# Loading the first operands in four pieces from two queues, and reordering the first projections

### What is the reference?

```python
xn = _rms_norm(h, norm_mix_g)
proj = xn @ w_in                       # q_a 512, k_a 128, v_a 128, q_r, k_r, v_r, g_r 512 each
attn = _swa_sink_attention(q_a, k_a, v_a, q_norm_g, k_norm_g, attn_sinks)   # q and k are RMS-normed per head
ret = _group_norm_heads(_retention(q_r, k_r, v_r), ret_norm_g) * silu(g_r)
h = h + concat(norm(attn), ret) @ w_out
xf = _rms_norm(h, norm_ffn_g)
for e in range(32):                    # top 4 of 32 experts, dense in weights read
    gu = xf @ w_gate_up[e] + b_gate_up[e]
    h += combine[:, e] * (act(gu) @ w_down[e] + b_down[e])
```

### Which lines change?

The transposed input comes in four pieces instead of two on the queue that SyncE issues to. The gain and the KV weights, in four pieces too, are issued by ScalarE. TensorE first multiplies a tile of ones with itself eight times into bank 6, which nobody reads. Behind the 16 main products of KV come all products for the leading columns, which stood between them. The first QA chunk is loaded ahead of x, and the table behind the second. The first half of KR comes ahead of the key transposes.

```diff
-            sp.dma_start(gain[:], a["g_mix"]).then_inc(ld_gain, 16)
-            for j in range(2):
-                sp.dma_start(xT[:, 4 * j:4 * j + 4, :], a["xT"][:, 4 * j:4 * j + 4, :]).then_inc(ld_xT[j], 16)
-                sp.dma_start(slot(0).rearrange("p (k n) -> p k n", k=KT)[:, 4 * j:4 * j + 4, :],
-                             w_in[:, 4 * j:4 * j + 4, 512:768]).then_inc((slot_half, slot_full[0])[j], 16)
-            sp.dma_start(table[:], a["small_table"]).then_inc(ld_tab, 16)
+            for j in range(4):
+                sp.dma_start(xT[:, 2 * j:2 * j + 2, :], a["xT"][:, 2 * j:2 * j + 2, :]).then_inc(ld_xT[j], 16)
+            load_in(1)
             sp.dma_start(h[:], a["x"].rearrange("(t p) d -> p t d", p=P)).then_inc(ld_x, 16)
             for j in range(4):
                 sp.dma_start(xm[32 * j:32 * j + 32, :], a["x_first"]).then_inc(ld_x, 16)
             sp.dma_start(xa, a["x_middle"]).then_inc(ld_x, 16)
-            load_in(1)
             load_in(2)
+            sp.dma_start(table[:], a["small_table"]).then_inc(ld_tab, 16)
+            load_in(3)
             for j in range(3):
                 sp.dma_start(bstage[32 * j:32 * j + 32, :], a["b_gate_up"][0]).then_inc(ld_bias, 16)
-            load_in(3)
...
         @block.scalar
+            w_kv = a["w_in"][0].rearrange("(k p) n -> p k n", p=P)
+            act.dma_start(gain[:], a["g_mix"]).then_inc(ld_gain, 16)
+            for j in range(4):
+                act.dma_start(slot(0).rearrange("p (k n) -> p k n", k=KT)[:, 2 * j:2 * j + 2, :],
+                              w_kv[:, 2 * j:2 * j + 2, 512:768]).then_inc(kv_part[j], 16)
...
-                dve.wait_ge(ld_xT[k // 4], 16)
+                dve.wait_ge(ld_xT[k // 2], 16)
...
-                    if chunk[0] == 0 and k == 4:
-                        next_chunk()
-                    if chunk[0] == 0 and k % 2 == 0:
+                    if g == KV and k % 2 == 0:
+                        pe.wait_ge(kv_part[k // 2], 16)
                         pe.wait_ge(xg_gain, k // 2 + 1)
...
-                    if left and g == KV:
-                        ins = project_left(k, rhs, q)
+                if g == KV:
+                    for k in range(KT):
+                        ins = project_left(k, src[:, k * w:(k + 1) * w], q)
...
+            pe.wait_ge(ones_set, 1)
+            for i in range(8):
+                T.matmul(bank[6][:, 0:P], ones[:], ones[:], start=True, stop=True)
             project(KV)
             project(QA)
             project(QA)
+            project_turned(KR, KR_BANKS)
+
             pe.wait_ge(ld_tab, 16)
-
             pe.wait_ge(kn_ready, 1)
             for g in range(KV_HEADS):
                 ins = transposes(bank[5][:, g * 256:(g + 1) * 256], [kn[:, t, js[g]] for t in range(NT)])
             ins.then_inc(qkT_ps, 1)
             T.transpose(bank[6][:, 0:64], knm, ident[0:64, 0:64]).then_inc(qkT_ps, 1)
-            project_turned(KR, KR_BANKS)
             project_turned(KR, KR_BANKS)
```

More of the change, by code:

```diff
@@ L304, in build @@
             sem(f"loaded_{n}") for n in ("x", "table", "mixer_table", "bias", "bdown"))
-        ld_gain, ld_xT, slot_half = sem("loaded_gain"), [sem(f"loaded_xT{j}") for j in range(2)], sem("slot0_half")
+        ld_gain, ld_xT, kv_part = sem("loaded_gain"), [sem(f"loaded_xT{j}") for j in range(4)], [sem(f"kv_weights{j}") for j in range(4)]
         stored = sem("stored")
@@ L1051, in next_chunk @@
                 c = chunk[0]
-                pe.wait_ge(slot_full[pre_slot(c)], 16 * (c // EARLY + 1))
+                pe.wait_ge(slot_full[pre_slot(c)], 16 * (c // EARLY + (pre_slot(c) > 0)))
                 return slot(pre_slot(c))
@@ L1061, in project @@
                 k0 = 0 if w == 256 or first == 2 else per
[L1062 to L1066, removed]
+                src = slot(0) if g == KV else next_chunk()
                 if k0 == 0 and g == VR:
@@ L1335, in out_chunk @@
                 s = pre_slot(w_out[k // 2])
-                pe.wait_ge(slot_full[s], 16 * (w_out[k // 2] // EARLY + 1))
+                pe.wait_ge(slot_full[s], 16 * (w_out[k // 2] // EARLY + (s > 0)))
                 return slot(s)
```

### Where does the old version spend its time?

How to read it: one execution, slowest core, us unless ns; L and a number is a source line. 1 busy time by engine, 2 the same in 40 slices (tenths; PEclk the granted TensorE clock), 3 DMA queues, 4 the chain that set the end, 5 groups by cost and what they waited for, 6 DMA issues and landing times.

```text
span 1084.4 us, 12099 instructions
## 1 busy us (share of the span) xinstructions
PE 1013.3 (93%) x4845; PEld 414.6 (38%) x4845; DVE 281.7 (26%) x629; ACT 108.2 (10%) x219; POOL 31.9 (3%) x31
## 2 busy tenths in 40 slices
PE   7999989999999999999999899999999899899987
PEld 4765444333333333333333243333333333333322
DVE  2342443222222222222222122212221222122212
ACT  2031121000000000000000000000000000000000
POOL 1520100000000000000000000000000000000000
PEclk9999999999999999999999999999999999999999
DMA  9942597999999999999999999999999999999994
GB/s 299 386 184 94 225 377 292 424 427 427 426 428 429 427 426 428 427 429 426 427 429 428 427 427 428 427 427 429 427 427 429 426 428 429 426 427 429 427 426 180
DMA packets 37702, 425.91 MB, mean 393 GB/s; under 512 B 3824, under 2 KB 4848, under 8 KB 12976
## 3 DMA queue, kind: packets, MB, share of 16 engines
q1 hardware_dynamic: 37648, 425.12, 93.8%
HBM read 424.06 MB, written 1.05 MB: 392 GB/s over the span
## 4 chain that ended last, share of the span: by engine, by line
PE 56%; DMA 41%; issue 1%; DVE 1%; SPq 1%; ACT 0%; DVEq 0%; ACTq 0%
DMA ring<-in_w_down 36%; PE bank L1434 22%; PE bank L1453 11%; DMA ring<-in_w_gate_up 4%; PE bank L1402 4%; PE bank L1083 4%; PE bank L1415 3%; PE bank L1120 3%; PE bank L1300 3%; DMA ring<-in_w_in 1%; PE bank L1381 1%; PE bank L1446 1%; PE bank L1409 1%; PE bank L1138 0%; PE bank L1420 0%
## 5 line engine op out<-in xcount | busy, mean ns | idle before, releaser
L1434 PE MATMUL bank<-ring,xT 128*64 128x512 f32 x2048 | 454.6, 595 | 2.3 <-DMA ring<-in_w_gate_up 2.0
L1453 PE MATMUL bank<-ring,xT 128*64 128x512 f32 x992 | 223.2, 596 | 40.2 <-DMA ring<-in_w_down 40.2
L1434 PEld LDWEIGHTS bank<-ring,xT 128*64 128x64 f32 x2048 | 142.2, 137 | 272.3 <-issue 251.2
L994 DVE TENSOR_TENSOR h<-h,bank 128x512 f32<-128x512 f32 x128 | 81.9, 682 | 255.7 <-PE bank L1415 255.7
L1453 PEld LDWEIGHTS bank<-ring,xT 128*64 128x64 f32 x992 | 68.9, 137 | 190.6 <-issue 128.0
L948 DVE TENSOR_TENSOR xT<-bank,table 128x512 f32<-128x512 f32 x30 | 20.7, 691 | 219.4 <-PE bank L1402 219.4
L1415 PE MATMUL bank<-area 64*128 64x512 f32 x256 | 72.6, 645 | 0.9 <-ACT area L656 0.9
L980 DVE TENSOR_SCALAR area<-bank 128x512 f32<-128x512 f32 x32 | 22.1, 691 | 196.5 <-PE bank L1434 196.5
L1402 PEld LDWEIGHTS bank<-area,xr 128*128 128x128 f32 x480 | 61.1, 203 | 30.2 <-issue 30.2
L1402 PE MATMUL bank<-area,xr 128*128 128x128 f32 x480 | 67.0, 295 | 5.7 <-issue 5.7
L1083 PE MATMUL bank<-ring,xT 128*128 128x512 f32 (+1 forms) x128 | 55.1, 566 | 8.5 <-DMA ring<-in_w_in 7.4
(11 more groups left out here) (182 smaller groups left out, 393.3 us busy)
## 6 DMA issues: line engine op xcount, KB each, us to landing
ring<-in_w_gate_up SPq DMA_DIRECT2D x128, 2048.0 KB, 37.6
ring<-in_w_down SPq DMA_DIRECT2D x63, 2048.0 KB, 39.9
ring<-in_w_in SPq DMA_DIRECT2D x10, 1024.0 KB, 16.2
ring<-in_w_out SPq DMA_DIRECT2D x4, 1024.0 KB, 15.0
ring<-in_w_down SPq DMA_DIRECT2D x4, 512.0 KB, 23.8
ring<-in_mixer_table SPq DMA_DIRECT2D x1, 1136.0 KB, 19.8
xT<-in_xT SPq DMA_DIRECT2D x2, 544.0 KB, 5.0
ring<-in_w_in SPq DMA_DIRECT2D x2, 512.0 KB, 6.0
```

The source lines that it names most:

```text
L994: V.tensor_tensor(o, o, bank[b + j][:], ALU.add).then_inc(add_sb, 1)
L1434: ins = T.matmul(bank[f][CAP * j:CAP * (j + 1), :], lhs, src[:, c0:c0 + 512], start=False, stop=(k == KT - 1))
L1453: ins = T.matmul(o[CAP * j:CAP * (j + 1), :], left[:, i, CAP * c:CAP * (c + 1)], src[:, i * D + j * 512:i * D + (j + 1) * 512], start=(c = ...
```

### How long did it take before?

| | us |
|---|---|
| time, median of 3 (1087.99 to 1088.5) | 1088.36 |
| the profiled execution's own time | 1086.19 |
| its span in the trace | 1084.4 |
| TensorE (PE) busy | 1013.3 (93%) |
| VectorE (DVE) busy | 281.7 (26%) |
| ScalarE (ACT) busy | 108.2 (10%) |
| GpSimd (POOL) busy | 31.9 (3%) |

### What was predicted before the run?

TensorE's own work was taken to bound the kernel to about 70 us, and transfers at 427 GB/s from some 190 us, tied to the mixer's freed slots. 1088.36 - 3.2 = 1085.2 us, 8 in 10 between 1083.5 and 1087.4.

### Did it help?

Run time stayed within half a per cent, down by 0.21%.

| | before | after |
|---|---|---|
| time, median of 9 runs each | 1088.11 us (1087.85 to 1088.51) | 1084.91 us (1084.34 to 1086.45) |
| the profiled execution's own time | 1086.19 us | 1085.92 us |
| its span in the trace | 1084.4 us | 1084.1 us |

The ratio of the times is 0.9979 with a 95% interval of 0.9971 to 0.9987, which is 2.3 us (1.4 to 3.2) less. The medians are 3.2 us apart. The two profiled executions are nearer to each other than the medians: that of before lies 1.9 us under its median, that of after 1.0 us over its own. So the gain isn't read from the spans but from where the work stands in the traces.

A forecast was written before the change was run, and what follows sets the result against it.

The forecast's parts named there:

- That the end follows the mixer one for one: Whole kernel: what the mixer's start gains should reach the end nearly one for one, as transfers wait for freed slots.
- The first product at 5.3 us: Start of KV: with quarters of the weights on two queues, TensorE's first product comes near 5.3 us instead of 6.76.
- KV done near 14 us at full clock, near 16.5 at the low one: End of KV: near 14 us, or near 16.5 if the ones leave the clock low; QA starts 3.4 to 5.9 us earlier.
- the better case: End of KV: near 14 us, with the main products at the fast rate.
- The products of ones: Ahead of KV: some 1.7 us of work followed by a pause, which might leave the clock low.
- The leading columns' products under 1.93 us: KV, behind the main products: they take under 1.93 us, the time of the 64 with twice the columns.
- the forecast's 0.86 us: KV's main products: at the fast rate they take about 8 x 0.86 us.
- The wait ahead of the query transposes, 1.4 us: Behind KR: TensorE waits some 1.4 us while VectorE needs 8.9 us; query transposes come at 45 to 47 us.
- The sum: 3.2 us won, 1085.2 us: Whole kernel: the mixer's gain, likeliest 3.2 us, taken from 1088.36 us gives 1085.2 us.
- the term: Mixer, at the query transposes: a gain of 2 to 4 us, likeliest 3.2 us.
- The other side, at 1089.9 us: Mixer: late x and key transposes delay norms and GpSimd's bias work; it ends 1.5 us later; slower had chance 0.05.

### Why the time and the direction came as predicted, and which sizes were off

**The main cause.** From about 16 to 70 us TensorE pauses only 1.25 us ahead of the query transposes and 1.06 us ahead of VR, the latter in the kernel before too. It gives back the ring's slots, so the end moves with it. The change starts the first QA products at 16.14 us instead of 19.89, and 2.33 us of that are left at the query transposes (46.90 us, before 49.23). The ratio 0.9979 is 2.3 us. It takes two parts of the change together. With the new loads alone QA began at 18.45 us and the kernel took 1085.84 us beside 1087.76; collecting the leading columns' products on top brought it to 15.95 us, 2.50 us more (this kernel, the one after without the products of ones, took 1085.15 us beside 1087.76). The collection alone, with the old loads, took 1088.98 us beside 1087.32, as QA's weights still landed at 19.4 us and the granted clock fell behind the wait.

**That the end follows the mixer one for one: right.** From the first expert product to the end eight traces show 921.4 to 923.4 us, whatever came before, and from some 190 us on the transfers run at 427 GB/s. That TensorE's release of slots is what ties the two was not tested by itself.

**The first product at 5.3 us: right**, it was 5.41.

**KV done near 14 us at full clock, near 16.5 at the low one: the outcome fell in the range, for another reason.** The step assumed that behind the first piece the weights would be there in time. They came at 5.41, 8.44, 10.63 and 13.19 us, and TensorE waited for each of them. From the second group on eight instructions took 1.99 us, the fast rate; the first took 2.60. (It is the durations that tell the slow start: the granted clock reads 1.00 there in all traces.) KV ended at about 16.1 us because of the last piece. With all the first loads on one queue, the pieces ahead of the QA chunk, a piece landed 4.7 us (median) after its issue instead of 7.6, and QA began at 13.55 us, near the better case. The transfers as a whole ran no faster then (372 GB/s from 5 to 12 us, 388 with two queues), so what changed is whose bytes came first: on two queues the pieces share the transfer engines with the QA chunk and x. The page "DMA: Bandwidth & Descriptors" of the Trainium skill, section "Issuing engines are not separate DMA queues", says that transfers started by different engines run on the same 16 DMA engines and interleave; these traces agree.

**The products of ones: mis-sized, and worth nothing.** I put them at 1.7 us; they took 3.79. Leaving them out didn't bring KV to 16.5 us, the time foreseen for a low clock: without them the first 24 instructions take 7.51 us, but the last piece lands at 13.0 us all the same, QA begins at 15.95 us and the kernel takes 1085.15 us, ratio 0.9978 against 0.9979 with them.

**The leading columns' products under 1.93 us: right**, 1.10 us in one block. In the kernel before a feature tile took 1.31 us at the fast rate with them between. Without them between, and with no wait, it takes 0.91 us (7.27 us for eight, with one queue; the forecast's 0.86 us was close), and its share of the block is 0.14. Eight times the difference is 2.1 us, most of the 2.50 us that the collection brought.

**The wait ahead of the query transposes, 1.4 us: right**, it was 1.25; the chain of VectorE and GpSimd took 8.9 us as before. What was not seen is that the order of the transposes makes only part of it. With the keys transposed ahead of KR as before, TensorE waits 0.98 us there instead, as x lands 2 to 3 us later and the keys aren't normed before 30.7 us. Counted from each trace's QA start the later place costs about 0.3 us net.

**The sum: 3.2 us won, 1085.2 us.** The measured 1084.91 us lies beside it, and so do the medians' 3.2 us. But in the trace the mixer's gain is 2.33 us (counted from 49.23 us in the first kernel, where the forecast had 49.0) and the ratio says 2.3: the term was some 0.9 us too large, since KV ended at 16.1 us, near the worse end of the range and not nearer to the 14 us of the better case. So that 1085.2 and 1084.91 us lie 0.3 us apart is partly luck. Whether the gain is over 0.2% isn't settled either: the ratio says 0.21%, its interval 0.13 to 0.29%.

**The other side, at 1089.9 us:** x did land 2.1 us later (19.26 us, before 17.16), yet the keys were normed by 29.9 us, before they were needed at 37.3. Late norms cost nothing with the keys at their new place.

### What carries over to other kernels?

When the first work is shortened, look at what the next stage waits for: here the collected products lost 1.2 us with the old order of loads and brought 2.5 us earlier work with the new one. The pieces put on a second queue didn't overtake what the first queue had issued here, they shared with it; that slowed the piece that was wanted first and quickened the one that was wanted later, and which of them is worth more is read from the waits of the engine that uses them. The products of ones were worth nothing here, where the products behind them waited for data anyway; a case without that wait wasn't tried.

### What did the runs show of the hardware?

Two waits of TensorE for a transfer, of 3.15 and 3.50 us, were each followed by products at a lower granted clock (0.50, the lower of the two levels, from 20 to 23 us behind the first and from 25 to 27 us behind the second), and each cost 1.7 us on top of the wait (15.70 us instead of 14.00 for 32 instructions, 8.83 instead of 7.13 for 16). The Trainium skill, page "TensorE: Matmul & The Clock Gate", section "HAM oscillation — how this bites in real kernels", tells of a kernel in which a wait for a transfer puts TensorE back to half rate, so that the next products start slowly; these two traces agree. In one trace, that of the kernel after, the clock also fell at 95 us behind a pause of only 0.88 us, which passed without a fall in the other seven traces; it cost 1.7 us of that execution, and what sets it off wasn't found. In the traces of three kernels (the one with the new loads alone, the one with the key transposes put back and the one with only the leading columns collected) the low stretch around 150 to 170 us was longer than in the others, and from the query transposes to the first expert product they took 114.0 to 114.4 us against 113.3 to 113.4; this too was not pursued. (The kernel after took 115.0 us, 1.7 of them at 95 us.)
